# The low part of each weight unit made by VectorE alone, and both parts in halves of 1024 columns

### What does this kernel compute?

```python
# D_MODEL 1024, SEQ 256, BATCH 1, DEPTH 2, MEM_LEN 256, 4 heads of 256
# POOL_WINDOWS (2, 4, 8, 16), CONV_WIDTH 31, D_FF 3584, 8 experts, top 2, all float32
def conv_module(h, pw1_w, pw1_b, dw_w, dw_b, ln_g, ln_b, pw2_w, pw2_b):
    D = h.shape[-1]
    a = h @ pw1_w + pw1_b
    u = a[..., :D] * jax.nn.sigmoid(a[..., D:])
    u_pad = jnp.pad(u, ((0, 0), (CONV_WIDTH - 1, 0), (0, 0)))
    v = lax.conv_general_dilated(
        u_pad, dw_w[:, None, :], window_strides=(1,), padding="VALID",
        dimension_numbers=("NWC", "WIO", "NWC"), feature_group_count=D) + dw_b
    v = jax.nn.silu(layer_norm(v, ln_g, ln_b))
    return v @ pw2_w + pw2_b

def mem_cross_attention(h, mem_n, wq, wkv, wo):
    B, S, D = h.shape
    M = mem_n.shape[1]
    q = (h @ wq).reshape(B, S, N_XA_HEADS, XA_HEAD_DIM)
    kv = mem_n @ wkv
    k = kv[..., :D].reshape(B, M, N_XA_HEADS, XA_HEAD_DIM)
    v = kv[..., D:].reshape(B, M, N_XA_HEADS, XA_HEAD_DIM)
    scores = jnp.einsum("bshd,bmhd->bhsm", q, k).astype(jnp.float32) * (XA_HEAD_DIM ** -0.5)
    p = jax.nn.softmax(scores, axis=-1).astype(v.dtype)
    o = jnp.einsum("bhsm,bmhd->bshd", p, v).reshape(B, S, D)
    return o @ wo

def swiglu(h, w_gu, w_down):
    gu = h @ w_gu
    return (jax.nn.silu(gu[..., :D_FF]) * gu[..., D_FF:]) @ w_down

def moe_swiglu(h, w_router, w_gu, w_down):
    logits = (h @ w_router).astype(jnp.float32)
    top_vals, top_idx = lax.top_k(logits, TOP_K)
    top_w = jax.nn.softmax(top_vals, axis=-1)
    gates = jnp.sum(jax.nn.one_hot(top_idx, N_EXPERTS, dtype=jnp.float32) * top_w[..., None], axis=-2)
    out = jnp.zeros_like(h)
    for e in range(N_EXPERTS):
        out = out + swiglu(h, w_gu[e], w_down[e]) * gates[..., e:e + 1].astype(h.dtype)
    return out

def reference(x, mem, ...):
    mem_n = rms_norm(mem, mem_norm_g)
    for i in range(DEPTH):
        hn = rms_norm(x, mix_pre_g[i])
        y = pool_mixer(hn, ...) if i % 2 == 0 else conv_module(hn, ...)
        x = x + rms_norm(y, mix_post_g[i])
        y = mem_cross_attention(rms_norm(x, xa_pre_g[i]), mem_n, xa_wq[i], xa_wkv[i], xa_wo[i])
        x = x + rms_norm(y, xa_post_g[i])
        hn = rms_norm(x, ffn_pre_g[i])
        y = swiglu(hn, ...) if i % 2 == 0 else moe_swiglu(hn, ...)
        x = x + rms_norm(y, ffn_post_g[i])
    return x
```

### What does the change do?

The helper `share` and GpSimd's part of the split are gone, with GpSimd's semaphore. ScalarE makes the high part of a unit in two activations of 1024 columns, each with its own increment of `s_hi`. VectorE makes the low part in two operations of 1024 columns, the first of which waits for the first half of the high part alone; one increment of `s_lo` follows the second. GpSimd keeps its constants, its loads of rows and one memset.

```diff
--- before.py
+++ after.py
@@ -48,9 +48,8 @@
 RING = 6
 STASH = 4
 SPLIT = 3
+HALF = UNIT // 2
 TAPS_PW1, TAPS_KV = 3, 6
-SHARE_CONV = 768
-SHARE = 1792
 NT = 512
 STEPS = F // NT
 PER_STEP = 6
@@ -158,8 +157,7 @@
 
         landed = [sem(f"landed{i}") for i in range(RING)]
         s_hi = sem("s_hi")
-        s_lo_v = sem("s_lo_v")
-        s_lo_p = sem("s_lo_p")
+        s_lo = sem("s_lo")
         s_used = sem("s_used")
         s_in, s_col, s_mem, s_mem2 = sem("s_in"), sem("s_col"), sem("s_mem"), sem("s_mem2")
         s_row = [sem(f"s_row{i}") for i in range(ROW_SLOTS)]
@@ -241,14 +239,7 @@
         def wait_low(eng, u):
 
             q, r = u
-            eng.wait_ge(s_lo_v, RING * q + (r + 1))
-            eng.wait_ge(s_lo_p, RING * q + (r + 1))
-
-        def share(u):
-
-            q, r = u
-            n = RING * q + r if isinstance(q, int) else 0
-            return SHARE_CONV if U["pw1"] + 1 <= n < U["pw2"] + 1 or n == moe + 2 else SHARE
+            eng.wait_ge(s_lo, RING * q + (r + 1))
 
         stash = [buf_a[:, 0:UNIT], buf_v[:, :, :].rearrange("p b d -> p (b d)"), buf_b[:, 0:UNIT],
                  row[:, 1:3, :].rearrange("p i d -> p (i d)")]
@@ -268,20 +259,23 @@
             if early_load(u, early) is not None:
                 act.wait_ge(s_stash[early_load(u, early)], 16)
             wait_used(act, u, SPLIT)
-            nc.scalar.activation(w_hi[:, r % SPLIT, :], source(u, early), ACT.Copy).then_inc(s_hi, 1)
+            for half in range(2):
+                o = slice(half * HALF, (half + 1) * HALF)
+                nc.scalar.activation(w_hi[:, r % SPLIT, o], source(u, early)[:, o], ACT.Copy).then_inc(s_hi, 1)
 
         def split_lo(dve, u, early=False):
             q, r = u
-            m = share(u)
-            dve.wait_ge(s_hi, RING * q + (r + 1))
-            nc.vector.tensor_tensor(w_lo[:, r % SPLIT, 0:m], source(u, early)[:, 0:m], w_hi[:, r % SPLIT, 0:m].bitcast(F32),
-                                    ALU.subtract).then_inc(s_lo_v, 1)
+            for half in range(2):
+                o = slice(half * HALF, (half + 1) * HALF)
+                dve.wait_ge(s_hi, 2 * RING * q + (2 * r + 1 + half))
+                ins = nc.vector.tensor_tensor(w_lo[:, r % SPLIT, o], source(u, early)[:, o], w_hi[:, r % SPLIT, o].bitcast(F32),
+                                              ALU.subtract)
+            ins.then_inc(s_lo, 1)
 
         def load(sp, u, index):
             q, r = u
             if not (isinstance(q, int) and q == 0):
-                sp.wait_ge(s_lo_v, RING * q + (r + 1 - RING))
-                sp.wait_ge(s_lo_p, RING * q + (r + 1 - RING))
+                sp.wait_ge(s_lo, RING * q + (r + 1 - RING))
             sp.dma_start(raw[:, r, :], stream[bass.ds(index, 1), :, :].rearrange("a p n -> p (a n)")
                          ).then_inc(landed[r], 16)
 
@@ -335,8 +329,7 @@
                 if k < RING - STASH:
                     load(sp, u, moe + PER_FFN - RING + k)
                 else:
-                    sp.wait_ge(s_lo_v, RING * u[0] + (u[1] + 1 - RING))
-                    sp.wait_ge(s_lo_p, RING * u[0] + (u[1] + 1 - RING))
+                    sp.wait_ge(s_lo, RING * u[0] + (u[1] + 1 - RING))
                     sp.sem_inc(landed[u[1]], 16)
             sp_units(STEPS, E * STEPS)
             sp.wait_ge(s_over, 1)
@@ -351,21 +344,6 @@
 
         @block.gpsimd
         def _(pool):
-            def split_lo(u, early=False):
-                q, r = u
-                m = share(u)
-                pool.wait_ge(s_hi, RING * q + (r + 1))
-                nc.gpsimd.tensor_tensor(w_lo[:, r % SPLIT, m:], source(u, early)[:, m:], w_hi[:, r % SPLIT, m:].bitcast(F32),
-                                        ALU.subtract).then_inc(s_lo_p, 1)
-
-            def split_next(n):
-
-                while unit_at[0] < n:
-                    split_lo(unit(unit_at[0]))
-                    unit_at[0] += 1
-
-            unit_at = [0]
-
             def load_row(i):
                 pool.dma_start(row[:, i % ROW_SLOTS, :], rows[i:i + 1, :].partition_broadcast(P)
                                ).then_inc(s_row[i % ROW_SLOTS], 16)
@@ -385,7 +363,6 @@
             nc.gpsimd.iota(rank[:, :], [[-1, E]], base=E, channel_multiplier=0,
                            allow_small_or_imprecise_dtypes=True).then_inc(s_const, 1)
 
-            split_next(U["pool"] + 3)
             pool.wait_ge(s_pd, NC)
             load_row(3)
             pool.wait_ge(s_pb, 2 * NB)
@@ -393,34 +370,14 @@
             load_row(5)
             pool.wait_ge(s_t, NB)
             load_row(6)
-            split_next(U["ffn"] + 3)
             pool.wait_ge(s_t, 2 * NB)
             load_row(7)
-            split_next(U["pw1"] + 3)
             pool.wait_ge(s_t, 3 * NB)
             load_row(8)
-            split_next(U["q1"] + 3)
             pool.wait_ge(s_p2, NB)
             load_row(9)
-            split_next(U["o1"] + 2)
             pool.wait_ge(s_sc, 2 * HEADS)
             nc.gpsimd.memset(acc, 0.0).then_inc(s_acc, 1)
-            split_next(moe + RING)
-
-            def expert_units(i0, i1, p=0):
-                with pool.Fori(i0, i1) as i:
-                    for k in range(RING):
-                        q, r = plus(MOE0, k)
-                        split_lo((q + E * STEPS * p + i, r))
-
-            expert_units(1, STEPS - 1)
-            for k in range(PER_FFN - RING, PER_FFN):
-                split_lo(unit(moe + k), True)
-            expert_units(STEPS, E * STEPS)
-            pool.wait_ge(s_over, 1)
-            flag = pool.value_load(over_i[0:1, 0:1], min_val=0, max_val=1)
-            with pool.If(flag > 0):
-                expert_units(0, E * STEPS, 1)
 
 
         @block.scalar
```

### What does the profiler show before the change?

The page is one execution under the profiler, slowest core; times in us unless marked ns, Lnnn a source line. Parts: engine busy times, 40 slices in busy tenths (PEclk is TensorE's granted clock), DMA queues, the critical chain, the costliest instruction groups (busy, mean ns, idle before and its releaser), DMA issues.

```text
span 1777.6 us, 23565 instructions
## 1 busy us (share of the span) xinstructions
PE 1634.2 (92%) x7964; PEld 1377.1 (77%) x7964; DVE 1252.5 (70%) x1298; ACT 1042.9 (59%) x977; POOL 1058.3 (60%) x445
## 2 busy tenths in 40 slices
PE   7688999996989778799999999999999999999996
PEld 7586788886977567688788788788788788788785
DVE  6655344445899554688778787887787887777886
ACT  5444334433445444477677677677677677677674
POOL 2412244442643112199589598698698698697794
PEclk9889999998989889799999999999999999999998
DMA  8533355553521332397789799798898898899892
GB/s 348 182 126 107 122 189 186 189 189 112 204 100 48 118 130 101 158 360 281 307 353 371 284 368 379 299 371 339 312 379 338 332 367 349 315 366 350 322 379 83
DMA packets 63650, 453.88 MB, mean 255 GB/s; under 512 B 7024, under 2 KB 7152, under 8 KB 9456
## 3 DMA queue, kind: packets, MB, share of 16 engines
q1 hardware_dynamic: 62160, 447.98, 65.8%
q0 software_dynamic: 1440, 5.24, 0.8%
HBM read 452.15 MB, written 1.05 MB: 255 GB/s over the span
## 4 chain that ended last, share of the span: by engine, by line
PE 84%; DVE 11%; issue 3%; ACT 1%; DMA 0%; DVEq 0%; ACTq 0%
PE ps L293 76%; DVE buf_b L951 4%; PE ps L1380 2%; PE ps L1285 2%; DVE w_lo L277 1%; PE ps L1197 1%; DVE buf_k L1067 1%; PE ps L1141 1%; PE ps L1212 1%; DVE stat L724 1%; PE ps L1139 1%; ACT w_hi L271 1%; DVE res L758 1%; DVE buf_c L753 0%; PE ps L1347 0%
## 5 line engine op out<-in xcount | busy, mean ns | idle before, releaser
L358 POOL TENSOR_TENSOR w_lo<-raw,w_hi 128x256 fp32r<-128x256 f32 (+1 forms) x419 | 1039.5, 2489 | 670.4 <-ACT w_hi L271 653.6
L277 DVE TENSOR_TENSOR w_lo<-raw,w_hi 128x1792 fp32r<-128x1792 f32 (+1 forms) x419 | 846.8, 2022 | 380.6 <-ACT w_hi L271 375.9
L271 ACT ACTIVATE w_hi<-raw 128x2048 fp32r<-128x2048 f32 x419 | 804.3, 1920 | 444.5 <-PE ps L293 442.3
L293 PE MATMUL ps<-w_hi,xt_hi 128*128 128x512 f32 x1744 | 691.5, 397 | 18.3 <-DVE xt_lo L983 5.9
L293 PE MATMUL ps<-w_lo,xt_hi 128*128 128x512 f32 x1744 | 685.3, 393 | 0.0
L293 PE MATMUL ps<-w_hi,xt_lo 128*128 128x512 f32 x1744 | 684.3, 392 | 0.0
L293 PEld LDWEIGHTS ps<-w_hi,xt_hi 128*128 128x128 f32 x1744 | 332.0, 190 | 94.5 <-issue 12.5
L293 PEld LDWEIGHTS ps<-w_lo,xt_hi 128*128 128x128 f32 x1744 | 331.7, 190 | 70.6
L293 PEld LDWEIGHTS ps<-w_hi,xt_lo 128*128 128x128 f32 x1744 | 332.3, 191 | 65.8
L293 PE MATMUL ps<-xt_hi,w_hi 128*128 128x256 f32 x384 | 112.7, 293 | 9.5 <-DVE xt_lo L740 8.8
L293 PE MATMUL ps<-xt_lo,w_hi 128*128 128x256 f32 x384 | 111.3, 290 | 0.0
(11 more groups left out here) (206 smaller groups left out, 1089.9 us busy)
## 6 DMA issues: line engine op xcount, KB each, us to landing
raw<-stream SPq DMA_DIRECT2D x419, 1024.0 KB, 4.8
row<-rows POOLq DMA_DIRECT2D x10, 512.0 KB, 5.0
buf_b<-mem SPq DMA_DIRECT2D x1, 1024.0 KB, 4.9
res<-x SPq DMA_DIRECT2D x1, 1024.0 KB, 17.2
buf_c<-mem SPq DMA_DIRECT2D x1, 1024.0 KB, 5.1
buf_a<-stream SPq DMA_DIRECT2D x1, 1024.0 KB, 8.2
buf_v<-stream SPq DMA_DIRECT2D x1, 1024.0 KB, 10.1
buf_b<-stream SPq DMA_DIRECT2D x1, 1024.0 KB, 4.8
```

The costliest lines, as they stand in the source:

```text
L271: nc.scalar.activation(w_hi[:, r % SPLIT, :], source(u, early), ACT.Copy).then_inc(s_hi, 1)
L277: nc.vector.tensor_tensor(w_lo[:, r % SPLIT, 0:m], source(u, early)[:, 0:m], w_hi[:, r % SPLIT, 0:m].bitcast(F32), ALU.subtract).then_inc( ...
L293: mm = nc.tensor.matmul(out_ap, lhs, rhs, start=start and i == 0, stop=stop and i == 2)
L358: nc.gpsimd.tensor_tensor(w_lo[:, r % SPLIT, m:], source(u, early)[:, m:], w_hi[:, r % SPLIT, m:].bitcast(F32), ALU.subtract).then_inc(s_l ...
```

### What were the times without the change?

| | |
|---|---|
| time, three runs | 1779.11, 1779.10, 1773.57 us; median 1779.1 us |
| span of the profiled execution | 1777.6 us |
| TensorE matmul busy | 1634.2 us (92%) |
| VectorE busy | 1252.5 us (70%) |
| ScalarE busy | 1042.9 us (59%) |
| GpSimd busy | 1058.3 us (60%) |
| convolution, 490 to 560 us | TensorE 59.5 of 70 us, VectorE 66.3, GpSimd 34.0 |
| experts, 900 to 1500 us | TensorE 591.3 of 600 us, VectorE 476.8, ScalarE 429.1, GpSimd 485.6; DMA share 0.89, 346 GB/s |
| a step of six units in the experts, from the chain | 16.43 us of matmuls in 16.87 us |

### What was expected?

The prediction took TensorE to bound the experts and VectorE the convolution. Its terms, +3 +10 -16.6 -4 -1 = -8.5 us, gave 1771 us, 0.5% faster, with a range of 1762 to 1781 us.

### What happened to the run time?

Faster: a run takes 1.1% less time than it did.

The changed kernel takes 1757.5 us (median of 4 runs, 1755.8 to 1758.8) against 1777.9 us before (4 runs): a ratio of 0.9887, 95% interval 0.9872 to 0.9901, so 1.1% or about 20 us faster.

The account below looks back on a forecast made before the run.

Parts of the forecast that it names:

- The taps beside GpSimd: Convolution: GpSimd's long pieces hold the taps up; the stretch's 146 taps took 74.6 us and need 58 us, -16.6 us.
- The added columns: Convolution: VectorE's larger low parts make five units grow by 1.5 us and three by 2.6 us together, +10 us.
- the three units at the end: End of the convolution: three units grow by 2.6 us together, part of the +10 us.
- VectorE run without a break: Convolution: VectorE bounds, running the taps without a break from about 494 to 586 us, with low parts between them.
- The convolution module's first product: Stage before the convolution's taps: GpSimd's pieces delayed a low part and taps alike; some 4 us gained.
- 1 us for everything else outside the experts: Elsewhere in the kernel: shorter latency gains 1 us.
- The experts: Experts: VectorE's added work still fits; the accumulation TensorE awaits once per expert starts some 0.4 us later, +3 us.
- The rival of the prediction: Experts: VectorE falls behind at each expert change, TensorE waits 2 to 3 us in each of eight, 1788 us; slower 0.13.

### Why the direction was right and the size was wrong

**The main cause.** GpSimd's pieces of 1280 columns around the convolution kept VectorE from working while they ran: each took 2.6 to 2.8 us from it. Changing nothing but the share there, from 768 to 1792 columns for VectorE, brought the old kernel from 1776.8 to 1757.3 us, the time of the whole change (1757.5). Putting 16 pieces of useless GpSimd work into the changed kernel brought it to 1791.3. That the first of these reaches the very time of the whole change is partly chance: in the profiled executions the share alone gained 15.4 us before the experts and the whole change 25.3, but the share alone gained another 4.4 in the experts, 2.6 of them by a higher clock, while the whole change lost 4.6 there and behind them. The offloading was a loss in itself: VectorE's 1280 columns take 1.4 us at the 1.07 ns a column that 768 and 1792 columns give (0.96 and 2.06 us), so handing them to GpSimd saved VectorE 1.4 us and held it up for some 2.7.

**The taps beside GpSimd (right in mechanism, a little small).** The prediction took from twelve taps at 10.23 us against 0.40 us a tap elsewhere that GpSimd holds the taps up, and forecast 6.5 us for the stretch from the second layer's values to the end of the taps (16.6 saved, 10.1 added). It gave 9.1 us. The taps gave 16.1 us. The added columns cost 9.0: two halves take 2.27 us until the next instruction starts where 768 columns took 0.88, so 1.4 us more a unit in place of 1.5, and the three units at the end took 2.1 us more in place of 2.6. Two multiplications at the head of a chunk's taps, also held before, took 0.73 us in place of 1.56. Lastly, VectorE's wait before the first low part fell from 3.71 to 2.51 us; the prediction had VectorE run without a break here.

**The convolution module's first product (right).** For the stage before, where the pieces delay a low part and taps, 4 us were forecast and 4.1 measured. A low part of 768 columns took 3.75 us there beside a piece, and 0.96 elsewhere.

**The term that was mis-sized: 1 us for everything else outside the experts.** The forecast took 16.6, 4 and 1 us of gain and 3 and 10 us of loss to 8.5 us (they add up to 8.6). The 1 us is the step that failed. It was put down as "shorter latency elsewhere", with no look at VectorE's rows outside the convolution, though the mechanism had just been found there and GpSimd runs everywhere. The two traces give 4.1 us before the second step of the dense SwiGLU, 3.1 us from there to the convolution module and 4.9 us between the taps and the experts: 12.1 us. Two rows alone hold 5.2 of them. In the kernel before, an operation on 2 elements a partition in each of two normalisations (at 421 and 711 us) took 2.75 and 2.76 us beside a 1280-column piece, and 0.16 us after the change; both stood on the chain that TensorE waited for. The share of 768 columns was in force there too: the first units of the convolution module are split while layer 0 is still being normalised, and the condition in `share` also names the third unit of the experts.

The rest of the 12.1 us lies in smaller things: the 256-column pieces hold the same chains for 0.4 to 0.9 us at a time, and TensorE's granted clock was 0.92 before and 0.96 after in the 46 us after the pooling mixer, where 192 matmuls took 24.91 and 23.41 us. With the share alone changed, the 256-column pieces stay, and the 4.1 us of the first stages are not there (-0.3). With the halves taken out of the changed kernel they are (4.2), and with the halves alone they are not (0.5). So the halves don't bring them. The kernel with 16 pieces of useless GpSimd work has no piece before 410 us, so up to there it is the changed kernel; it gained 2.9 us in the first stages, and in those 46 us its granted clock was 0.92 again and the 192 matmuls took 25.17 us. So some 3 us belong to the pieces of 256 columns, and the other 1.2 to a clock that differs without them.

**The experts (right in size, not in make-up).** Forecast was a loss of 3 us, for the accumulation that starts later. Measured was a loss of 2.3 us. TensorE's wait for the accumulation grew from 15.3 to 17.6 us, 2.3 us in all. Beside it, the stretch after a change of expert runs at a lower granted clock in some of the experts: a piece of 60 matmuls takes 13.64 us at full clock and up to 16.03 below it. These cost about 5.9 us over the full clock in the kernel before, 7.9 in the changed one and 3.3 with the share alone. The other way, the remaining pieces of matmuls became some 0.05 us shorter each in most steps (16.43 us before and 16.38 after for 72 matmuls), about 2.4 us in all, for a reason that stays open. Here is the kernel before in two such stretches, in the windows (busy us of each engine, then the granted clock):

```profile
1009.54:1024.80 15.26, 15.26 (x63) 12.40 (x62) 9.98 (x8) 8.16 (x5) 8.79 (x5) 0.89 0.57 216
...
1138.22:1152.00 13.78, 13.78 (x64) 11.34 (x63) 10.08 (x8) 8.16 (x5) 8.89 (x5) 1.00 0.66 241
```

Whether one of the changes brings the lower clock about was not settled. It does differ between executions of one kernel: the four with the share alone took 1754.6, 1755.0, 1759.6 and 1760.5 us at a mean granted clock of 0.967, 0.966, 0.962 and 0.962. So 2 or 3 us of clock in the experts can't be put down to a change. The rival of the prediction, VectorE falling behind at each change of expert for 1788 us, did not happen: no wait for a low part stands among TensorE's waits after the change, and VectorE idles 47 us of 580 for a high part.

**The end (not foreseen, 2.3 us).** Behind the last expert VectorE stands at the branch over the second pass. The gap there, which the profile gives to no releaser, is 1.57 to 1.58 us in the three kernels without halves and 3.87 to 4.05 us in the three with them. The row of the kernel before and of the changed kernel:

```profile
1767.18 0.06 DVE L1121 MEMSET over<- 128x1 f32 x1 [1.58 <-issue]
...
1746.53 0.06 DVE L1078 MEMSET over<- 128x1 f32 x1 [4.05 <-issue]
```

The program that is jumped over is longer with the halves; that this is the reason is an inference.

**The halves (nothing).** Alone, with GpSimd's shares kept, they gave 1779.5 us against 1776.8, and taking them out of the changed kernel left it at 1756.9. They let VectorE start after 1.05 us of ScalarE's work and not 1.92, but TensorE hardly waited for low parts before (5.3 us in all).

The Trainium skill's page "SBUF — State Buffer", section "Who interferes with whom", says that VectorE and GpSimd share a pair of ports under an exclusive lock, that a VectorE instruction with two inputs in SBUF contends with a GpSimd instruction that reads SBUF, and that the one that comes second is blocked altogether. The traces agree: the held instructions are mostly taps, low parts and small TENSOR_TENSOR operations with both inputs in SBUF (2.75 us where 0.16 is usual), while VectorE's operations with one input from PSUM kept their 0.47 to 0.48 us in the convolution, also beside a piece (at 452.27 us beside one from 451.44 to 455.17). The other way round it holds too: GpSimd's 256 columns, 0.72 us when VectorE is quiet, took 2.58 us behind VectorE's 2.02 us. One held form has a single tensor as input, the TENSOR_SCALAR that starts a chunk's taps: 3.10 us beside a piece of useless work, and 0.41 with GpSimd quiet. The Trainium skill's page "GPSIMD Engine Reference", section "3.1 Elementwise — side-by-side cycle accounting", gives 4497 ns for an elementwise operation on two inputs of 2048 float32 columns on GpSimd and 2293 ns on VectorE. Worked out from that page, 1280 columns would be an estimate of 2.8 us on GpSimd; the trace before has 2.88 us for a piece with nothing in its way, and VectorE took 2.29 us for 2048 columns in one operation, in the changed kernel without the halves.

### What carries over to other kernels?

Work handed from VectorE to GpSimd isn't free for VectorE: compare the time that the piece runs on GpSimd with the time that it would take on VectorE, and where the first is the longer, as 2.7 us against 1.4 us here, the split loses where VectorE has work to do meanwhile, however idle GpSimd is. Look for the signature in every stage and not only in the one that bounds: a tiny VectorE operation (here 128x2) whose duration jumps to that of a GpSimd piece that started just before it. And when a mechanism is found in one stage, count its rows in all stages before writing "elsewhere 1 us".

### What did the runs show of the hardware?

- A GpSimd piece of 1280 columns of float32 holds VectorE's two-input operations on SBUF, and a TENSOR_SCALAR with one tensor as input, for 2.6 to 2.8 us when it starts first, also when the two engines read and write different tiles (two halves of a low part: 5.12 us instead of 2.36).
- Which one waits is a matter of order. GpSimd's 256 columns behind VectorE's 1792 end 0.6 us after VectorE does. That cost taps that stood behind them 0.5 us. In the experts VectorE waits for a high part behind most low parts (110 of 600 us), so that such a piece often falls into a wait; that the split of 1792 to 256 did no harm there is an inference from this.
- One number instead of the whole change gave the same time, 1757.3 us against 1757.5. What freeing GpSimd altogether gained before the experts (9.9 us more) was lost in and after them in the profiled executions: 6.7 us in the experts, with the lower clock and the longer accumulation, and 2.3 us at the end.
